# Order of TensorE's work at the last step of two attentions: the weighted sum earlier, two output blocks of the second token block later

### What is the reference?

```python
h = x
for i in range(DEPTH):                      # i = 0: latent attention, i = 1: dilated attention
    g = norm_g[i]
    hn = rms_norm(h, g[0])
    y = mla_mixer(hn, ...) if i % N_MIXERS == 0 else dilated_mixer(hn, ...)   # ends in o @ w_o
    h = h + rms_norm(y, g[1])
    h = h + rms_norm(swiglu(rms_norm(h, g[2]), ffn_w_in[i], ffn_w_out[i]), g[3])
    h = h + (p[i] @ ple_w_proj[i]) * jax.nn.sigmoid(h @ ple_w_gate[i])
```

### Which lines change?

In both attentions the transposes of the last probabilities go into the middle of `wo1(0)`, and the weighted sum follows directly behind `wo1(0)`, ahead of `wo2(0)`. `wo1(1)`, which stood between the sum and `wo3(0)`, moves behind `wo3(0)`, where it is followed by `wo2(1)`. The transposes of `h` for the first token block, which stood in the middle of `wo3(1)`, come ahead of it. In the dilated attention ScalarE copies the first head's transposed probabilities out ahead of the output of the last pair but one. All products stay the same.

```diff
@@ TensorE, latent attention
-            wo1(0)
-            mla_probs(last)
+            wo1(0, lambda: mla_probs(last))
+            mla_sum(last, lambda: None)
             pe.wait_ge(ot_ready, 3)
             wo2 = wo_part(0, 2)
             wo2(0)
-            mla_sum(last, lambda: None)
-            wo1(1).then_inc(chunk_used, 1)
             pe.wait_ge(ot_ready, last + 1)
             wo3 = wo_part(0, 3)
             wo3(0).then_inc(y0_ready, 1)
+            wo1(1).then_inc(chunk_used, 1)
             wo2(1).then_inc(chunk_used, 1)
-            wo3(1, lambda: turn_block(T_FFN0, 0)).then_inc(chunk_used, 1)
+            turn_block(T_FFN0, 0)
+            wo3(1).then_inc(chunk_used, 1)
@@ TensorE, dilated attention
-            wo1(0)
-            d_turn(last, 1)
+            wo1(0, lambda: d_turn(last, 1))
+            d_values_sum(last, 1)
             pe.wait_ge(d_ready, 6)
             wo2 = wo_part(1, 2)
             wo2(0)
-            d_values_sum(last, 1)
-            wo1(1).then_inc(chunk_used, 1)
             pe.wait_ge(d_ready, PAIRS)
             wo3 = wo_part(1, 3)
             wo3(0).then_inc(y0_ready, 1)
+            wo1(1).then_inc(chunk_used, 1)
             wo2(1).then_inc(chunk_used, 1)
-            wo3(1, lambda: turn_block(T_FFN1, 0)).then_inc(chunk_used, 1)
+            turn_block(T_FFN1, 0)
+            wo3(1).then_inc(chunk_used, 1)
@@ ScalarE, dilated attention
             d_exp(last, 1)
+            d_pcopy(last, 0)
             d_out(last - 1)
-            d_pcopy(last, 0)
             ahead(C_WO[1] + 1)
             d_pcopy(last, 1)
```

### What did one profiled run look like?

The page is one execution under the profiler, slowest core; times in us unless marked ns, Lnnn a source line. Parts: engine busy times, 40 slices in busy tenths (PEclk is TensorE's granted clock), DMA queues, the critical chain, the costliest instruction groups (busy, mean ns, idle before and its releaser), DMA issues.

```text
span 1469.2 us, 22214 instructions
## 1 busy us (share of the span) xinstructions
PE 1432.5 (98%) x9070; PEld 1279.6 (87%) x9070; DVE 647.7 (44%) x1346; ACT 713.2 (49%) x920; POOL 1058.5 (72%) x262
## 2 busy tenths in 40 slices
PE   7899999999999999999999999999999999999997
PEld 6788888889999999888888889898888898898885
DVE  5545555034233222265550345566650566456613
ACT  6775555345444444555553445535453346345540
POOL 5366988966566656769889668758889577588891
PEclk9999999999999999999999999999999999999999
DMA  7475555545665555455555465345565555355560
GB/s 227 157 282 191 184 190 183 200 174 185 191 197 162 190 182 170 167 187 177 201 178 195 172 254 184 115 172 190 183 210 207 216 191 173 115 203 199 179 222 29
DMA packets 64670, 271.19 MB, mean 185 GB/s; under 512 B 6122, under 2 KB 28832, under 8 KB 37953
## 3 DMA queue, kind: packets, MB, share of 16 engines
q1 hardware_dynamic: 39596, 242.22, 47.7%
q10 hardware_dynamic: 24981, 27.61, 5.7%
HBM read 268.68 MB, written 8.21 MB: 188 GB/s over the span
## 4 chain that ended last, share of the span: by engine, by line
PE 91%; DVE 5%; ACT 2%; issue 1%; DMA 0%; SPq 0%; DVEq 0%; ACTq 0%
PE psum L449 87%; PE psum L618 1%; PE psum L881 1%; PE psum L527 0%; DMA h<-x 0%; ACT prob L1288 0%; DVE prob L1780 0%; DVE newton L1526 0%; DVE psum L1685 0%; DVE psum L1695 0%; ACT xt_both L1089 0%; DVE nmax L1782 0%; DVE xt_both L1610 0%; DVE rstd L1529 0%; ACT probT L1294 0%
## 5 line engine op out<-in xcount | busy, mean ns | idle before, releaser
L441 POOL TENSOR_TENSOR w_lo<-raw,w_hi 128x2048 fp32r<-128x2048 f32 (+2 forms) x248 | 1045.2, 4229 | 370.7 <-ACT w_hi L1071 370.4
L1071 ACT ACTIVATE w_hi<-raw 128x2048 fp32r<-128x2048 f32 (+2 forms) x248 | 432.7, 1754 | 146.1 <-DMA raw<-w_tail 89.7
L449 PE MATMUL psum<-xt_both,w_hi 128*128 128x512 f32 (+1 forms) x2272 | 497.1, 341 | 0.8 <-DVE dqk L1828 0.8
L449 PEld LDWEIGHTS psum<-xt_both,w_hi 128*128 128x128 f32 x2272 | 382.3, 190 | 41.1 <-issue 1.3
L449 PE MATMUL psum<-xt_both,w_lo 128*128 128x256 f32 x1728 | 318.9, 282 | 0.0
L449 PE MATMUL psum<-w_hi,xt_both 128*128 128x256 f32 (+3 forms) x1328 | 316.4, 328 | 1.5 <-DVE xt_both L1610 1.4
L449 PEld LDWEIGHTS psum<-xt_both,w_lo 128*128 128x128 f32 x1728 | 265.7, 191 | 11.6
L449 PEld LDWEIGHTS psum<-w_hi,xt_both 128*128 128x128 f32 x1328 | 229.0, 190 | 17.2 <-issue 2.6
L449 PE MATMUL psum<-w_lo,xt_both 128*128 128x256 f32 (+3 forms) x664 | 210.9, 325 | 0.0
L449 PEld LDWEIGHTS psum<-w_lo,xt_both 128*128 128x128 f32 x664 | 126.0, 190 | 7.0
L1159 ACT ACTIVATE lanes<-lanes 128x256 f32<-128x256 f32 x88 | 36.8, 418 | 166.6 <-DVE lanes L1647 107.8
(11 more groups left out here) (212 smaller groups left out, 1335.5 us busy)
## 6 DMA issues: line engine op xcount, KB each, us to landing
raw<-w_tail SPq DMA_DIRECT2D x156, 1024.0 KB, 4.9
raw<-w_dil SPq DMA_DIRECT2D x24, 1024.0 KB, 4.9
raw<-w_mix SPq DMA_DIRECT2D x24, 1024.0 KB, 4.8
raw<-w_dil SPq DMA_DIRECT2D x16, 576.0 KB, 3.7
bias_tiles<-bias_rows ACTq DMA_DIRECT2D x1, 6912.0 KB
gbuf<-gain_rows ACTq DMA_DIRECT2D x12, 512.0 KB, 5.3
dbias<-bias_tiles ACTq DMA_DIRECT2D x16, 384.0 KB, 6.1
raw<-w_dil SPq DMA_DIRECT2D x8, 384.0 KB, 4.5
```

The source lines that it names most:

```text
L441: nc.gpsimd.tensor_tensor(w_lo[:, s, 0:width], raw[:, s, 0:width], w_hi[:, s, 0:width].bitcast(F32), ALU.subtract).then_inc(lo_split, 1)
L449: return nc.tensor.matmul(dst, lhsT, rhs, start=start, stop=stop)
L1071: nc.scalar.activation(w_hi[:, s, 0:width], raw[:, s, 0:width], ACT.Copy).then_inc(hi_split, 1)
```

### How fast was the old version?

| | |
|---|---|
| median of 3 runs | 1473.3 us (1472.84 to 1473.36) |
| the profiled execution, its time and its span | 1471.05 us, 1469.2 us |
| granted TensorE clock, mean | 0.997 |
| busy share of the span: TensorE matmuls, weight loads, VectorE, ScalarE, GpSimd | 98%, 87%, 44%, 49%, 72% |
| chain of work that ended last, by engine | PE 91%, DVE 5%, ACT 2%, issue 1% |

### What did the forecast say?

The prediction took TensorE to bound the kernel, its matmuls busy for 98% of the span. Removed waits of 3.6 us less 1.2 us added gave -2.4 us from 1473.3 us: 1470.9 us, range 1469.6 to 1472.6.

### Did it help?

The edit hardly moved the run time (-0.25%).

With the change the kernel took 1468.18 us (median of 10 runs, 1466.12 to 1469.8), the kernel before 1472.41 us beside it (10 runs, 1470.96 to 1473.46). The ratio is 0.9975, 95% interval 0.9967 to 0.9983: faster by 0.25%, 3.7 us by the ratio. The profiled executions took 1467.47 us after and 1471.05 us before, their spans 1465.7 and 1469.2 us.

A forecast was written before the change was run, and what follows sets the result against it.

The forecast's parts named there:

- The bound: Whole kernel: TensorE's matmuls are busy for 98% of the span, so only its idle time can be won.
- The wait ahead of the transposes: First token block's transposes of h, each attention: 1.15 us wait goes, as does 0.2 us between their halves.
- The split behind them: First feed-forward matmuls, each attention: about 0.45 us wait goes, as one whole block instead of half covers the split.
- The step that failed: Second token block's transposes of h: the prediction counted no gain there.
- The added waits: Earlier weighted sum: about 0.3 us in latent attention; in dilated, 0.15 us before second transposes and 0.7 us before sum.
- The sum: Both attentions together: 3.6 us removed and 1.2 us added, giving -2.4 us.
- The time: Whole kernel: 1470.9 us, range 1469.6 to 1472.6; chance 0.24 of faster by over 0.2%.
- The way to slower: Second output chunk's later release holds ScalarE before second token block's rows: 3.3 us lost per attention, 1477.5 us; slower 0.06.

### Why the prediction had the right cause and too small a sum

The main cause of the measured outcome, 0.25% faster (ratio 0.9975, interval 0.9967 to 0.9983), is that the norm of the first token block and the split behind it no longer stop TensorE. In the two traces 1.94 us of waits go in the latent attention (1.32 us ahead of the transposes of `h`, 0.62 us behind them) and as much in the dilated one. Both halves of the change are needed for it. With the output blocks alone moved the kernel took 1472.47 us against 1472.05 us (ratio 1.0001), because 2.2 and 1.9 us of wait for the last heads took the place of the waits removed; in its trace the clock also fell to half behind both. With the sum alone moved it took 1471.88 us (ratio 0.9998), because nothing was removed.

- **The bound.** That TensorE bounds the kernel and that only its idle time can be won was right. Its matmuls are busy 98% of the span before and after.
- **The wait ahead of the transposes.** The forecast was 1.15 us in each attention, from 4.1 us of cover before, 5.2 us of norm and 5.5 us of cover after. The norm measured 5.2 us again and the wait went. Measured between the starts of successive matmuls the gain is 1.32 us. The forecast also let 0.2 us between the two halves of these transposes go. They did not: the eight take 1.27 us after and 1.31 us before, as TensorE still comes just when the first half of `h` is written.
- **The split behind them.** Forecast 0.45 us, the idle time written beside the first matmul of the feed-forward net. The start of that matmul came 0.62 us nearer to its predecessor's. The idle figure counts from the modelled end of the matmul before, which lies behind the moment when the next could have started; so a wait read there is too small.
- **The step that failed: the second token block was left out.** Its transposes were taken to have no wait, as the list of waits names none. But the n-th transpose of before and after shows 0.28 us gained in the latent and 0.29 us in the dilated attention: ScalarE begins the second block's squares 0.20 instead of 0.60 us behind the net's first matmul, and the eight transposes take 1.03 instead of 1.31 us. With the transposes of `h` put back into the middle of the last output block this gain went to zero in both attentions, the wait for the split came back (0.67 us), and the kernel took 1469.42 us, 1.7 us behind the change in the trace.
- **The added waits.** Forecast 0.3 us in the latent and 0.85 us in the dilated attention, 1.2 us in all. With the sum alone moved they measured 0.21 and 0.61 us, 0.8 us in all, so this term was 0.4 us too large. The mechanism was right: the sum waits for ScalarE's copy, which in the dilated attention comes behind the rounding of a weight chunk, 1.9 us. Part of the wait hides in the 0.35 us that stood ahead of the sum before already, with no releaser.
- **The sum.** Forecast -3.6 + 1.2 = -2.4 us; by the traces -3.9 removed, -0.6 at the second block and +0.8 added, -3.7 us. The whole trace shows -3.58 us, as the kernel's start came out 0.2 us longer in it. Of the difference of 1.3 us the second block, put at nothing, is the largest part with 0.6 us; 0.4 us is the added wait and 0.3 us the waits removed.
- **The time.** 1470.9 us, with a range down to 1469.6 us, was counted from 1473.3 us, a median of three runs. Beside the change the kernel before took 1472.41 us (10 runs), and over 27 other runs it had a median of 1472.05 us, from 1469.47 to 1474.21 us. So the start was 0.9 to 1.3 us too high, which moved the range out of reach together with the small sum; the measured 1468.18 us lies 1.4 us below it. What came, faster by over 0.2%, had been given a chance of 0.24. The range should have been wider than the spread that three runs can show.
- **The way to slower.** It was feared that the second output chunk, reported as used 3.3 us later, would hold ScalarE up ahead of the second token block's rows. In the latent attention the next transfer of weights was issued at 116.15 us instead of 113.01 us, 3.1 us later, and nothing was held up: ScalarE began the second block's squares earlier, as told above, and no wait of TensorE for a weight chunk appeared behind it.

The Trainium skill, Perfetto Trace Analysis, in Optimization Strategy, advises to look for the gaps between slices of the engine that bounds the kernel and to follow the semaphore waited for. The traces agree for the 1.15 us ahead of the transposes. The 0.28 us inside the second block's transposes were seen only by comparing the length of one merged row, 1.31 and 1.03 us.

### What carries over to other kernels?

Where one engine bounds and runs in order, work that is free to stand anywhere is best placed behind the instruction whose result sets a long chain on the other engines going, and in the length of that chain: here two blocks of 2.7 us against 5.2 us. Such a move needs whatever releases that instruction to be ready earlier, so here the two parts of the change were worth nothing apart and 3.6 us together. When the waits are summed, look at every later point that the same chain feeds, here the second token block, and do not trust a median of three for a change of 0.2%.

### What did the runs show of the hardware?

Behind a wait of about 2 us TensorE's clock may fall to its lower level, half of full speed, 1.2 instead of 2.4 GHz, for 3.4 us. With the output blocks alone moved it did so behind both new waits (2.2 and 1.9 us), and matmuls of 0.62 us a pair took 1.05 us. The same kernels all have two waits of 2.0 us for `ot_lo` in the later layers. In the profiled executions of before and of the change the clock fell behind the second of these, with the output blocks alone moved behind the first, and with the sum alone moved behind neither. Stretches of time with the granted clock behind the busy times, before and then with the sum alone moved:

```profile
1246.00:1250.00 4.00, 3.16 (x10) 2.53 (x10) 2.48 (x4) 1.49 (x1) 4.00 (x2) 0.72 0.15 59
```

```profile
1246.00:1250.00 4.00, 2.01 (x21) 1.64 (x18) 3.90 (x7) 2.61 (x2) 4.00 (x2) 1.00 0.59 231
1250.00:1254.00 4.00, 4.00 (x19) 3.31 (x18) 0.65 (x1) 0.00 (x0) 4.00 (x2) 1.00 0.01 4
```

Set side by side, the two traces move by 1.64 us at this place, close to the 1.7 us that half a clock over 3.4 us costs. By this price, executions of one kernel with two such waits could differ by 0, 1.6 or 3.3 us; the 3.3 us are an estimate, as no trace here has the clock fall behind both.

The mean granted clock of each run, read to 0.001, says how far this explains the 4.7 us between the lowest and the highest run of the kernel before. One stretch of 3.4 us at half clock lowers the mean by 0.0012 (3.4 x 0.5 / 1469), so the reading is coarse: the profiled executions of before and of the change hold one such stretch each and read 0.997 and 0.996. Of the 27 runs 13 have a clock of 0.997, with a median of 1471.12 us, and 14 have 0.996 or 0.995, with a median of 1473.2 us. So the clock goes along with 2.1 us. The 13 runs still differ among themselves by 2.6 us (1469.47 to 1472.05 us), so it is not the only cause. The gain of the change does not seem to rest on it: at a clock of 0.997 the change has a median of 1467.74 us (4 runs), 3.4 us less than before, and the kernel with the transposes of `h` midway 1469.49 us (8 runs), 1.6 us less.

The profiled executions of before and of the change each hold one such stretch, so the -3.58 us between them is free of its price.

The Trainium skill, TensorE: Matmul & The Clock Gate, in Part 1, says that the clock is granted whole or at half and that the number of slow matmuls at the start of one kernel varies from run to run. The traces agree with both: every lowered stretch behind these waits is at 0.50, and at the kernel's start, where the program is the same, a pair of matmuls took 0.62 us at 12.68 us in one execution and 1.05 us at 12.20 us, and still at 13.48 us, in another.
